# Gate stages in single steps, their roots ahead of the first sigmoid, and gate and V matmuls on h without its norm

### What does this kernel compute?

```
n = rms_norm(h, g_ffn[i]);  h = h + square(relu(n @ ffn_w1[i])) @ ffn_w2[i]
gate = sigmoid(rms_norm(h, g_ple[i]) @ ple_w_gate[i])
h = h + gate * (p[i] @ ple_w_proj[i])
# layer 1 mixer
z = gelu(rms_norm(h, g_mix[1]) @ w_uv);  u, v = halves of z;  v = rms_norm(v, v_g)
y = (u * (w_s @ v + b_s)) @ w_out
```

### What was edited?

- pg is split: pg (8 gate matmuls, or 32 for gi 2), sz (VectorE, product with the root, gi > 0), sg (sigmoid), pp (p's matmuls and VectorE's product), pa (VectorE's add and the store). gate_steps lays them in slots: pg, sz, sg of a chunk in slot i, pp and pa in slot i+2, its square for gn in slot i+3.
- nm and rs of all later groups stand in slot 1, after the second pg and ahead of the first sigmoid.
- For gi > 0, nT holds h * g (cp on ScalarE during w2); no ap for them.
- gn's squares are summed by POOL in two new accumulators; "halved" leaves the last square to a second statistics matmul; gi 2 works four chunks in one instruction ("quads").
- V's j = 0, 1 read h * g: group 0 copied by ScalarE in slots 10 to 13, groups 1 and 2 by VectorE after the gate. Their root per token comes by a new statistics step nc (matmuls with one column) and rc (Ln, Exp), and Gelu applies it as its scale. gn's aps overwrite nT later, before j = 2; j = 2, 3 go group by group.
- n0 of stage 1's group 0 is summed by POOL. The bank pool gets bank 5 but in stage 1, layer 0.

The last three hunks are of ScalarE's program (sg) and of VectorE's (sz, cp).

```diff
+def by_chunk(ph, gi, st):
+    return ph == "nh" or ph == "n0" and (st, gi) != (1, 0)
+def halved(st, ph, gi):
+    return ph in ("pn0", "pn1") and gi > 0 or ph == "gn" and gi == 1 and st != NST - 1
+def quads(ph, gi):
+    return ph == "gn" and gi == 2
...
-        if kind == "wx":
+        if kind == "wx" or gi:
             out.append(("cp", st, ph, gi, dc))
...
+def gate_steps(st, l, tails):
+    ng = len(groups_of(st))
+    chunks = gate_chunks(st, l)
+    n = len(chunks)
+    slots = [[("pg",) + ch] for ch in chunks] + [[] for _ in range(5)]
+    for i, ch in enumerate(chunks):
+        if ch[2]:
+            slots[i].append(("sz",) + ch)
+        slots[max(i, 1)].append(("sg",) + ch)
+        slots[i + 2] += [("pp",) + ch, ("pa",) + ch]
+    head = [[t for t in unslot(tail) if t[0] in ("nm", "rs")] for tail in tails]
+    slots[1] = slots[1][:1] + unslot(head) + slots[1][1:]
+    if l == 0:
+        for i, (_, _, gi, dc) in enumerate(chunks):
+            slots[i + 3].append(("sq", st, "gn", gi, dc))
+        for c in range(8):
+            slots[10 + c // 2].append(("cp", st, "gn", 0, c))
+        slots[n - 2] += [("nc", st, 0), ("nm", st, "gn", 0)]
+        slots[n - 1] += [("rc", st, 0), ("rs", st, "gn", 0)]
+        for gi in range(1, ng):
+            slots[n + 2] += [("cp", st, "gn", gi, c) for c in range(8)]
+    return slots
...
+def v_steps(st):
+    mm = [[("nc", st, gi), ("nm", st, "gn", gi)] for gi in range(ng)]
+    rr = [[("rc", st, gi), ("rs", st, "gn", gi)] for gi in range(ng)]
+    head = [[], [], [], [], [], [], unslot(mm[1:]), unslot(rr[1:])]
+    for gi in range(ng):
+        for j in range(2):
+            for t in tiles_of(*grp[gi]):
+                out += head.pop(0) if head else []
+                out.append(("vv", st, gi, j, t))
+                if gi and j == 0 and (t in tiles_of(*grp[1])):
+                    c = 2 * (t - grp[1][0] // 128)
+                    out += [("ap", st, "gn", 0, c), ("ap", st, "gn", 0, c + 1)]
+    for gi in range(ng):
+        for j in range(2, 4):
+            for t in tiles_of(*grp[gi]):
+                out.append(("vv", st, gi, j, t))
+                if gi == 0 and j == 2:
+                    out += [("ap", st, "gn", 1, 2 * t), ("ap", st, "gn", 1, 2 * t + 1)]
...
-            gates[3 + c].append(("sq", 1, "n0", 0, c))
-            gates[5 + c].append(("nm", 1, "n0", 0, c))
+            gates[4 + c].append(("sq", 1, "n0", 0, c))
         for i, slot in enumerate(norm_tail(1, "n0", 0)):
-            gates[(12, 13, 14, 14, 15)[i]] += slot
+            gates[(13, 14, 15, 15, 16)[i]] += slot
...
-            pool = [0, 1, 2, 6, 7]
+            pool = [0, 1, 2, 6, 7] + ([5] if st == 0 or s[2] else [])
...
+            elif k == "sg":
+                if s[3]:
+                    act.wait_ge(ev[b], use)
+                    act.activation(r[:], r[:], AF.Sigmoid).then_inc(sgs, 1)
+            elif k == "sz":
+                dve.wait_ge(hs, H[ADREL[i - 3][1]])
+                dve.wait_ge(full[b], FULL[pg])
+                    dve.tensor_tensor(r[:], pb[b][:], rs, ALU.mult).then_inc(ev[b], 1)
+            elif k == "cp" and s[2] == "gn" and s[3]:
+                dve.tensor_scalar(nT[:, c, t0:t0 + n], hT[:, c, t0:t0 + n], cnt[:, GCOL["gn"] + c:GCOL["gn"] + c + 1], None, ALU.mult).then_inc(raws, 1)
```

More of the change, by code:

```diff
@@ L60, in norm_tail @@
 def norm_tail(st, ph, gi, lag=0):
-    out = [[] for _ in range(lag)] + [([] if by_chunk(ph, gi) else [("nm", st, ph, gi)]) + [("rs", st, ph, gi)]]
-    if not ph.startswith("fn"):
+    out = [[] for _ in range(lag)] + [([] if by_chunk(ph, gi, st) else [("nm", st, ph, gi)]) + [("rs", st, ph, gi)]]
+    if not (ph.startswith("fn") or ph.startswith("pn") and gi):
         out += [[("ap", st, ph, gi, c), ("ap", st, ph, gi, c + 1)] for c in range(0, 8, 2)]
@@ L215, in ffn_steps @@
     return out + more, tails
[L218 to L234, removed]
@@ L237, in gate_bundles, with gate_chunks @@
[L237 to L247, removed]
-def rv_tiles(s):
-    return [TPS] if s[2] == 2 else list(range(TPS))
-def gmlp_steps(st, wait):
+def gate_chunks(st, l):
+    return [(st, l, gi, dc) for gi in range(len(groups_of(st))) for dc in (range(0, 8, 4) if gi == 2 else range(8))]
@@ L270, in gmlp_steps, with rv_tiles @@
                 out.append(("rv", st, gi))
+    return out
+def rv_tiles(s):
+    return [TPS] if s[2] == 2 else list(range(TPS))
+def gmlp_steps(st):
+    grp = groups_of(st)
+    ng = len(grp)
+    out = v_steps(st)
     queue = []
@@ L327, in stage_order @@
     out += steps
-    gates, wait = gate_bundles(st, 0, tails)
-    out += unslot(gates)
-    steps, wait = gmlp_steps(st, wait)
+    out += unslot(gate_steps(st, 0, tails))
+    steps, wait = gmlp_steps(st)
     out += steps
@@ L432 @@
 VG = Count()
+TSTAT = Count()
+TOK_RS = {}
+RAW = Count()
+SG = Count()
 WLAST = {}
@@ L853, in pe_program @@
                     pe.wait_ge(ev[b], use - 1)
+                if quads(ph, gi):
+                    for c in range(8):
+                        q = ("sq", st, ph, gi, c // 4 * 4)
+                        pe.wait_ge(sqs, SQ[q])
+                        ins = pe.matmul(pb[b][:, 0:n], ones_d[:], sqr[(RING[q] - 1) % 3][:, c % 4 * 128:(c % 4 + 1) * 128], start=(c == 0), stop=(c == 7))
+                    ins.then_inc(stat, 1)
+                    continue
+                if not chunk and halved(st, ph, gi):
+                    six, seven = ("sq", st, ph, gi, 6), ("sq", st, ph, gi, 7)
+                    pe.wait_ge(sus, SU[six])
+                    pe.matmul(pb[b][:, 0:n], ones_d[:], sumview(six, n), start=True, stop=False)
+                    pe.wait_ge(sqs, SQ[seven])
+                    pe.matmul(pb[b][:, 0:n], ones_d[:], sumview(seven, n), start=False, stop=True).then_inc(stat, 1)
+                    continue
                 sq = ("sq", st, ph, gi) + (chunk or (7,))
@@ L1250, in dve_program @@
                 dve.wait_ge(rss, RS["rs", st, ph, gi])
+                if ph == "gn":
+                    last = ("vv", st, gi, 1, tiles_of(t0, n)[-1])
+                    dve.wait_ge(full[BANK[last][0]], FULL[last])
                 o = nTh[:, c, :] if ph == "nh" else nT[:, c, t0:t0 + n]
```

239 lines of the change are left out of this document (178 added, 61 removed).

### Where does the old version spend its time?

One profiled execution on the slowest core, in us unless ns is written; L12 is line 12 of the kernel. 1 busy time (PEld: TensorE's weight loads), 2 busy tenths in 40 slices (PEclk: granted clock), 3 DMA queues, 4 the chain that ended last, 5 costly groups with the idle time before them and its releaser, 6 DMA issues.

```text
span 2080.9 us, 34455 instructions; the slowest of 8 cores (2079.0 to 2081.3 us)
## 1 busy us (share of the span) xinstructions
PE 1967.4 (95%) x11764; PEld 1010.4 (49%) x11764; DVE 858.9 (41%) x1744; ACT 749.0 (36%) x1501; POOL 257.8 (12%) x329
## 2 busy tenths in 40 slices
PE   6799999989999999998788999998899999999998
PEld 2454444435554444443355555554565555555554
DVE  2344431374563133217444343226646641343236
ACT  5475320263432333004566533105534322432014
POOL 2112001200001200121301200111000002100110
PEclk9799999999999999999889999999999999999999
DMA  8623333334434544337423333331454325433312
GB/s 183 114 50 62 71 72 71 66 56 77 76 63 71 100 74 82 71 61 210 94 31 70 62 61 68 65 57 31 90 90 92 62 50 93 79 64 62 63 30 92
DMA packets 39231, 157.84 MB, mean 76 GB/s; under 512 B 6280, under 2 KB 10888, under 8 KB 28552
## 3 DMA queue, kind: packets, MB, share of 16 engines
q0 software_dynamic: 22784, 129.05, 35.3%
q1 hardware_dynamic: 16280, 26.60, 4.3%
HBM read 273.66 MB, written 11.80 MB: 137 GB/s over the span
## 4 chain that ended last, share of the span: by engine, by line
PE 85%; DVE 6%; ACT 4%; issue 4%; POOL 0%; DMA 0%; DVEq 0%; ACTq 0%; SPq 0%; POOLq 0%
PE pb L1001 22%; PE pb L1011 22%; PE pb L1065 8%; PE pb L1035 8%; PE pb L1043 8%; PE pb L885 4%; PE pb L1027 3%; DVE nT L1253 3%; PE pb L991 2%; PE pb L913 1%; PE pb L921 1%; PE pb L1054 1%; DVE ad L1343 1%; PE pb L865 1%; PE pb L900 1%
## 5 line engine op out<-in xcount | busy, mean ns | idle before, releaser
L1001 PE MATMUL pb<-nT,wr 128*128 128x512 bf16 (+1 forms) x2560 | 471.9, 347 | 0.0
L1011 PE MATMUL pb<-arena,wr 128*128 128x512 bf16 (+1 forms) x2560 | 471.9, 347 | 0.0
L1011 PEld LDWEIGHTS pb<-arena,wr 128*128 128x128 bf16 x2560 | 229.1, 98 | 241.6
L1001 PEld LDWEIGHTS pb<-nT,wr 128*128 128x128 bf16 x2560 | 229.1, 98 | 241.2
L1324 DVE TENSOR_TENSOR arena<-ad 128x512 bf16<-128x512 f32 x320 | 191.6, 615 | 283.6 <-ACT ad L1197 283.5
L1197 ACT ACTIVATE ad<-pb 128x512 f32<-128x512 f32 x320 | 163.7, 532 | 299.2 <-PE pb L1001 298.3
L1081 ACT ACTIVATE sq<-hT 128x512 bf16<-128x512 f32 (+1 forms) x188 | 105.5, 561 | 372.4 <-DVE hT L1335 349.7
L1043 PE MATMUL pb<-nT,wr 128*128 128x512 bf16 (+1 forms) x960 | 191.9, 347 | 0.0
L1333 DVE TENSOR_TENSOR tp<-pb,rstd 128x512 f32<-128x512 f32 (+1 forms) x80 | 48.9, 611 | 339.9 <-PE pb L1011 339.5
L1035 PE MATMUL pb<-wr,nT 128*128 128x384 bf16 x1088 | 182.8, 330 | 4.9 <-DVE nT L1253 4.8
L1065 PE MATMUL pb<-arena,wr 128*128 128x512 bf16 (+1 forms) x960 | 177.1, 347 | 2.1 <-DVE tp L1380 2.1
(11 more groups left out here) (128 smaller groups left out, 1736.2 us busy)
## 6 DMA issues: line engine op xcount, KB each, us to landing
wr<-w POOLq DMA_DIRECT2D x64, 1024.0 KB, 9.4
wr<-w_v POOLq DMA_DIRECT2D x16, 768.0 KB, 9.0
wr<-w_u POOLq DMA_DIRECT2D x16, 768.0 KB, 7.7
wr<-w_x POOLq DMA_DIRECT2D x16, 768.0 KB, 7.6
hT<-xT SPq DMA_DIRECT2D x32, 256.0 KB, 5.9
wr<-w_g POOLq DMA_DIRECT2D x8, 1024.0 KB, 9.2
yT<-hT SPq DMA_DIRECT2D x32, 256.0 KB, 2.6
wr<-w_q POOLq DMA_DIRECT2D x4, 1024.0 KB, 14.0
```

The lines of the kernel that those rows point to most:

```text
L1001: ins = pe.matmul(out[:, 0:n], w[:, kc, f % 4 * 128:(f % 4 + 1) * 128], nT[:, kc, t0:t0 + n], start=(kc == 0), stop=(kc == 7))
L1011: ins = pe.matmul(out[:, 0:n], w[:, f, :], hid[:, f, t0:t0 + n], start=(f == 0), stop=(f == 31))
```

### How long did it take before?

| what | us |
|---|---|
| median of 3 runs | 2083.89 (2083.82 to 2085.65) |
| profiled execution: spans of its cores | 2079.0 to 2081.3 |
| core 7, the one read below | 2081.3 |

### What was expected?

PE was taken to bound the kernel (busy 95%, 85% of the chain), so only its waits and low clock could be won. Gains of 15.4, 5.5, 18.9 and 3.3 sum to 43.1 us, giving 2041 us, range 2036 to 2052.

### Faster or slower?

Faster: a run takes 1.7% less time than it did.

The changed kernel takes 2051.84 us (median of 4 runs) and the kernel before, beside it, 2084.77: 32.9 us less, ratio 0.983 with a 95% interval of 0.982 to 0.985. In some executions of either kernel the cores of one die were granted a lower clock and took longer (one of these four, at 2197.82 us): ratios, ranges and stage lengths leave such executions or cores out. Forecast were 2041 us (2036 to 2052): the direction and the place of the gain were right, the size was 10 us too large, and the result stands at the upper edge of the range, nearer to rival 2 (2049) than to the forecast. The profiled execution had spans of 2046.6 to 2051.5 us over its cores; core 7 (2047.4) is read again. All its cores show a clock of 0.98.

A forecast was written before the change was run, and what follows sets the result against it.

The forecast's parts named there:

- rival 2: At V's start, ScalarE's and VectorE's queues have little cover: 4 us more at each stage, 2049 us; chance 0.10.
- the four terms: Predicted gains: stage 0 layer 0 15.4 us, layer 1 5.5; stage 1 layer 0 18.9, layer 1 3.3.
- Gates at PE's pace: In the gates, PE sets the pace again: ten matmuls a chunk, 2.16 us, with ScalarE's lag unseen by PE.
- last sigmoid T+0.1: At V's start (T) in stage 0, ScalarE's last sigmoid comes at T+0.1, leading to the first Gelu at T+7.4.
- "No wait" for group 1's statistics (T+7.8): In V of stage 0, six banks hold 7.8 us of work, then group 1's statistics take PE 0.9, without waiting.
- 0 to 2 us for a cold clock: Behind the waits left over, PE's low clock was listed as an unknown cost of 0 to 2 us.
- Five banks at V's start in stage 1: In stage 1, layer 0, first Gelu at T+7.3 against five banks lasting 6.5 us: PE waits 0.8.
- Late ap: In V of stage 0, group 0's aps end at T+24.3, PE wants the last at T+22.7: wait 1.6 us.
- Stage 0, layer 1: Gate before attention: n0's root at 976.4, last ap at 985.4 where it was 991.28; gain taken as 5.5 us.
- Last gate: Stage 1, layer 1: PE done at 2071.4, VectorE's last products and adds at 2075.0; gain 3.3 us.
- Rival 1: POOL's sums hold every VectorE add: gate chunks 2.63 us in place of 2.16, 16.5 in all, 2057; chance 0.10.
- Rivals 3 and 4: First: short waits halve PE's clock in gates, up to 2119 us, chance 0.03. Second: gate chunks keep 2.7, 2076, chance 0.05.

The follow-up runs named there:

- run 1: Changed kernel with VectorE's sz (and so the sigmoid) put ahead of the product and add in each gate slot; stages sum to 550.0 us against 557.3.
- run 3: Changed kernel with the loads of v3 and p's second half issued behind POOL's last gn sum; stages sum to 554.6 us against 557.3.
- run 4: Changed kernel with bank 5 in the pool in stage 1, layer 0 too, group 2's statistics using the pool; stages sum to 551.3 us against 557.3.
- runs 6: Changed kernel with gate groups 1 and 2 reading h * g * root by aps, no sz or copies in w2; stages sum to 550.0 us against 557.3.
- runs 9: Changed kernel with gates on h * g * root by aps, late loads and six banks everywhere; ratio 0.976 to the kernel before.
- run 10: Changed kernel with sz first in stage 1, layer 0, aps in the other gates, late loads, six banks; 2033.13 to 2035.08 us, ratio 0.975 to before.

### Why the prediction came out as it did

- **The total lies inside the range by 0.2 us, and that is luck.** The same kernel, run again, took 2051.72 to 2053.47 us, so its runs straddle the range's end at 2052. The gain was 10 us smaller than forecast: 8 in the four terms, the rest in the output stage, the last MLP and the start.
- **Gates at PE's pace: right.** 2.16 us a chunk, sz 0.60 us from start to start (441.34 to 441.94; assumed 0.61, at most 0.79), no table load among the sigmoids, the wait for a square there but shorter (0.20 us, said 0.5).
- **V's start: wrong, by the order in the queue.** The step that failed is "last sigmoid T+0.1". I laid sz and the sigmoid right behind pg; gate_steps appends the product and add of slot i-2 first, as those were written into that slot two turns earlier. With the order assumed (run 1) gate and V measure 122.0 and 137.5 us; the prediction's sums were 121.7 and 137.1. That one reading is 6.1 of the 6.8 us missing in these two terms; the rest is 0.3 and 0.4 us in the sums. Even in that order the last sigmoid ended at T+0.8, not T+0.1.
- **"No wait" for group 1's statistics (T+7.8): wrong by 2.97 us.** The last sum ended at T+10.7. Part is the order; part is that POOL had two DMA issues between its sums (1.3 us, run 3). I had asked whether the weights come in time and not what their issue holds up on POOL. "0 to 2 us for a cold clock" was too small: 1.4 in stage 0, 1.3 in the eight matmuls of stage 1 and 1.7 in the output matmuls of stage 1, 4.4 in all.
- **Five banks at V's start in stage 1: right place, 0.8 said, 2.51 measured.** The order explains 1.0 of it (1.48 in run 1).
- **Late ap: 1.6 said, 0.67 measured** (0.33 and 0.34). Cover for the copies was there: eight in 5.0 us.
- **Stage 0, layer 1: 5.5 said, 4.5.** The root of n0 ended 36.2 us behind the gate's start (said 33.8): its sum was awaited 0.69 us, and one more sigmoid that waited for its sz stood ahead of it. With sz first the gate was 1.2 us shorter and attention behind it 0.6 longer.
- **Last gate: 3.3 said, 3.1.** (Its own terms, 2081.3 less 2075.0, 1.7 and 1, give 3.6.) VectorE was the later engine there, as forecast: PE ended at 2040.7, the last add, four chunks wide, at 2044.9.
- **Not foreseen:** what the number of banks does outside gate and V. U of stage 0 got 1.3 us shorter with the sixth bank; output of stage 1 got 2.5 longer and the last MLP 0.5, and run 4, with six banks everywhere, takes both back.
- **Rival 1 is refuted for this kernel.** The 64 adds of core 7:

```profile
L1523 DVE TENSOR_TENSOR hT<-hT,ad x64: 691/692/1654, 413.5 to 2040.8; 128x512 f32<-128x512 f32 x64
```

Their mean, 0.715, is 0.023 over the median: 1.5 us of holding in all 64, not 16.5. The holding is real but rare here: one sum of squares on VectorE took 1.50 us beside a POOL sum and 0.55 after it.

```profile
450.06 1.50 DVE L1531 SCALAR_TENSOR_TENSOR tp<-arena 128x384 bf16<-128x384 bf16 x1
...
451.50 0.55 DVE L1531 SCALAR_TENSOR_TENSOR tp<-arena 128x384 bf16<-128x384 bf16 x1
```

The Trainium skill, SBUF — State Buffer, section "Who interferes with whom", has the two exclude each other for a whole instruction. This pair agrees: POOL's sum ran to 451.14, and the held one took 0.4 us more behind it. Where aps and sums met, in runs 6 and 9, it came to 4 to 5 us of VectorE's time in one gate.
- **Rival 2 had the mechanism**, ScalarE's queue and what hangs on it with little cover: 3 us a stage in place of its 4. I gave it 0.10. **Rivals 3 and 4** fell: clock 1.00 in the first three gates and 0.98 in the last, no chunk of 2.7 us.

Attention of stage 1 took 179.4 to 186.1 us from kernel to kernel and core to core, with no edit in it. The granted clock goes with it: two cores of one execution of run 10, 184.8 us at 0.90 and 181.4 at 0.92.

```profile
958.70:1143.50 184.80, 152.50 (x1284) 93.01 (x1303) 83.17 (x209) 115.76 (x294) 40.31 (x47) 0.90 0.36 68
959.20:1140.60 181.40, 149.88 (x1303) 90.91 (x1303) 82.31 (x209) 115.50 (x294) 40.45 (x47) 0.92 0.37 70
```

Most cores of the changed kernel took 184.4, most of runs 9 and 10 181 to 182: some 3 us of the 18 in whole runs lie there, outside the sum of stages. What makes a core fall into one or the other stays open.

### What carries over to other kernels?

When steps are dealt into slots by a loop that writes ahead (i, i+2, i+3), write out one slot in full, per engine, before counting: the append order is the queue order, and 1.5 us on one engine became 3 per stage. When a bottleneck engine is freed of waits inside a stage, price the seam behind it: what the other engines still owe there, DMA issues on a working engine included, and what the clock adds behind a long wait. In this order, to move a factor past a matmul paid where the factor comes late (V), and not in three of the four gates, where it was there early; in the fourth, where aps met POOL's sums, it paid 2.4 us.

### What was not expected of the hardware?

Waits of 1.29 and 1.69 us on PE at V's start left the 86 matmuls behind at 14.14 us; with one of 2.97 they took 15.55, the first of them at half clock. Matmuls with one column followed each other some 0.025 us apart (451.40 to 451.57 for eight). Gelu with a scale per token took 0.59 us, without one 0.49.
